# Expert routing in a diffusion block: where the shift is added, how the gather operand is split, how prefix sums are taken, when the residual is transposed

## The edit

The shift is no longer added to every token by GpSimd before the split; it goes through a small tensor in memory into `shift_pk` and is added to the gathered columns by VectorE (`take_gathered`, which was on ScalarE). ScalarE writes the first bf16 part straight from PSUM, VectorE makes the remainder from PSUM in one instruction (`rest_of`, placed between the routing's instructions), ScalarE makes the second part and GpSimd all 8 third parts. The prefix sums over the four groups of tokens are accumulated by PE in `bank[7]`. PE no longer broadcasts the shift to rows. The residual is transposed by PE after the loop, and VectorE reads it from PSUM. The table of the square root is loaded before the "wo" tiles are read. Some buffers move.

```diff
@@ -97,7 +97,10 @@
 
...
     for name, n, e in stages:
-        if name in ("BTr", "xTr", "mg2"):
+        if name in ("BTr", "xTr", "mg2", "xtok", "htok"):
+            continue
+        if name == "wo":
+            items += [("wo", i, "V") for i in range(8)] + [("htok", i, "V") for i in range(8)]
             continue
...
-        shift_row = ssd_small[:, 0:D]
-        h2tok = area(33280, NC_LAT, D)
+        shift_pk = ssd_small[:, 0:KT]
...
+        sh_scr = nc.dram_tensor("sh_scr", [D], f32, kind="Internal").ap()
...
+            pool.wait_ge(ada2_read, 1)
+            pool.dma_start(sh_scr.rearrange("(k p) -> p k", p=P), ada[:, 24:32, 0], allow_slow_non_contiguous=True).then_inc(sh_out, 16)
             low_weights("wo", 3, 8)
+            pool.wait_ge(sh_out, 16)
+            pool.dma_start(shift_pk, sh_scr.rearrange("(p k) -> p k", k=KT)).then_inc(sh_in, 16)
...
-            def add_shift(q):
-
-                i, half = q % 4, q // 4
-                pool.wait_ge(act_read, read_no[place[("htok", q)]][1])
-                g.tensor_tensor(by_row(h2tok, i, half), by_row(h2tok, i, half),
-                                shift_row.rearrange("p (b f) -> p b f", b=KT)[:, :, 64 * half:64 * half + 64], ALU.add
...
-            for q in range(8 + 1):
-                if q < 8:
-                    add_shift(q)
-                if q >= 1:
-                    i, half = (q - 1) % 4, (q - 1) // 4
-                    pool.wait_ge(split_hi, q)
-                    g.tensor_tensor(by_row(h2tok, i, half), by_row(h2tok, i, half), by_row(parts[0], i, half), ALU.subtract
-                                    ).then_inc(split_lo, 1)
-            for q in range(Q_POOL):
+            for q in range(8):
...
                 g.tensor_tensor(by_row(parts[2], i, half), by_row(h2tok, i, half), by_row(parts[1], i, half), ALU.subtract
...
@@ -1173,39 +1174,23 @@
...
-                        mm(bank[5][:, 0:WIDE], shift_col[:, k, :], w_route[:, k, :], start=k == 0, stop=k == KT - 1)
-                    for k in range(KT):
-                        ins = mm(bank[6 + k // 4][:, P * (k % 4):P * (k % 4) + P], shift_col[:, k, :], ident[:, :],
-                                 start=True, stop=True)
+                        ins = mm(bank[5][:, 0:WIDE], shift_col[:, k, :], w_route[:, k, :], start=k == 0, stop=k == KT - 1)
                     last_of(ins, shift_mm)
...
-            for q in range(4):
-                to_tokens("xtok", q, xl)
             last_of(route(KT - 1), route_mm)
-            for q in range(4, 6):
-                to_tokens("xtok", q, xl)
             pe.wait_ge(lgT_ok, 1)
-            pe.wait_ge(shift_ok, 3)
+            pe.wait_ge(shift_ok, 1)
...
-            for q in range(6, 8):
-                to_tokens("xtok", q, xl)
             for q in range(8):
                 to_tokens("htok", q, u2T)
 
             pe.wait_ge(member_ok, 1)
-            for j, w in enumerate((strict, ones[:, :])):
-                ins = mm(bank[7][:, P * j:P * j + P], w, both.rearrange("p i e -> p (i e)"), start=True, stop=True)
+            for i in range(NC_LAT):
+                for j in range(i + 1):
+                    mm(bank[7][:, NE * i:NE * i + NE], strict if j == i else ones[:, :], both[:, j, :], start=j == 0, stop=j == i)
+            for j in range(NC_LAT):
+                ins = mm(bank[7][:, P:P + NE], ones[:, :], both[:, j, :], start=j == 0, stop=j == NC_LAT - 1)
             last_of(ins, pos_mm)
             pe.wait_ge(split_ok, 8)
...
@@ -1256,6 +1241,12 @@
                                     ins = mm(bank[3 + half][BS * odd:BS * odd + BS, :], aT[:, f + odd, :],
                                              w[:, f + odd, 512 * half:512 * half + 512], start=f == 0, stop=f == DE // P - 2)
                         last_of(ins, y_mm)
+            pe.wait_ge(loop_end, 1)
+            for q in range(8):
+                i, half = q // 2, q % 2
+                for m in range(4):
+                    ins = tr(bank[q][:, P * m:P * m + P], xl[:, 4 * half + m, P * i:P * i + P], ident[:, :])
+                last_of(ins, xl_tr)
...
@@ -1499,11 +1490,8 @@
...
             for m in range(KT):
-                if m == 4:
-                    act.wait_ge(shift_mm, 1)
-                    for half in range(2):
-                        A(shift_row.rearrange("p (b f) -> p f b", b=KT)[:, 64 * half:64 * half + 64, :],
-                          bank[6 + half][:, :].rearrange("p (f b) -> p f b", b=KT), ACT.Copy).then_inc(shift_ok, 1)
+                if m == 0:
+                    A(ms[:, 12:13], eps[:, :], ACT.Sqrt)
...
@@ -1513,19 +1501,15 @@
...
-            for q in range(8 + 3):
+            for q in range(8 + 2):
                 if q < 8:
                     i, half = q % 4, q // 4
                     src = got("htok", q)
-                    A(by_row(h2tok, i, half).rearrange("p b f -> p f b"), src[:, :].rearrange("p (f b) -> p f b", b=KT),
-                      ACT.Copy, scale=ms[:, 8 + i:9 + i]).then_inc(act_read, 1)
-                if 1 <= q < 9:
-                    i, half = (q - 1) % 4, (q - 1) // 4
-                    act.wait_ge(shifted, q)
-                    A(by_row(parts[0], i, half), by_row(h2tok, i, half), ACT.Copy).then_inc(split_hi, 1)
-                if q >= 3:
-                    i, half = (q - 3) % 4, (q - 3) // 4
-                    act.wait_ge(split_lo, q - 2)
+                    A(by_row(parts[0], i, half).rearrange("p b f -> p f b"), src[:, :].rearrange("p (f b) -> p f b", b=KT),
+                      ACT.Copy, scale=ms[:, 8 + i:9 + i]).then_inc(split_hi, 1)
+                if q >= 2:
+                    i, half = (q - 2) % 4, (q - 2) // 4
+                    act.wait_ge(dve_read, read_no[place[("htok", q - 2)]][1])
                     A(by_row(parts[1], i, half), by_row(h2tok, i, half), ACT.Copy).then_inc(split_mid, 1)
...
-            def take_gathered(n, half):
-
-                act.wait_ge(gather_mm, n * 2 + (half + 1))
-                A(xg[:, 4 * half:4 * half + 4, :].rearrange("p k s -> p (k s)"), bank[(0, 5)[half]][:, 0:4 * BS],
-                  ACT.Copy).then_inc(xg_ok, 1)
-
-            for half in range(2):
-                take_gathered(0, half)
...
-                        for half in range(2):
-                            take_gathered(blk + 1, half)
...
@@ -2001,14 +1975,14 @@
...
-            for q in range(8):
-                i, half = q % 4, q // 4
-                src = got("xtok", q)
-                v.tensor_copy(xltok[:, i, 512 * half:512 * half + 512], src[:, :]).then_inc(dve_read, 1)
             dve.wait_ge(iota_ok, 1)
             X = AX.X
             link(v.tensor_scalar(rev, rowid[:, 0:8], -1.0, 8.0, ALU.mult, ALU.add))
             link(v.tensor_tensor(strict, triu[:, :], ident[:, :], ALU.subtract))
+            nt = SUBS - 1
+            link(v.tensor_scalar(thr[:, 0, :], rowid[:, 1:1 + nt], float(BS), None, ALU.mult))
+            link(v.tensor_copy(thr[:, 1:, :], thr[:, 0:1, :].to_broadcast([P, NE - 1, nt])))
+            link(v.memset(cumx[:, 0:1], 0.0))
...
+            def rest_of(q):
+
+                i, half = q % 4, q // 4
+                dve.wait_ge(split_hi, q + 1)
+                v.scalar_tensor_tensor(by_row(h2tok, i, half).rearrange("p b f -> p f b"),
+                                       bk(place[("htok", q)])[:, :].rearrange("p (f b) -> p f b", b=KT), ms[:, 8 + i:9 + i],
+                                       by_row(parts[0], i, half).rearrange("p b f -> p f b"), ALU.mult, ALU.subtract
+                                       ).then_inc(dve_read, 1)
+
             first_max(ghot, gmax, lg, 4)
+            rest_of(0)
             v.tensor_tensor(gsc, lg, gmax[:, :, None].to_broadcast([P, NC_LAT, 4]), ALU.subtract).then_inc(exp_pre, 1)
             link(v.tensor_tensor(lmul.rearrange("p (i g) x -> p i g x", i=NC_LAT), le.rearrange("p i (g x) -> p i g x", g=4),
                                  ghot[:, :, :, None].to_broadcast([P, NC_LAT, 4, 8]), ALU.mult))
             link(v.tensor_reduce(lsel, lmul.rearrange("p (i g) x -> p i x g", i=NC_LAT), X, ALU.add))
+            rest_of(1)
             first_max(hot[0], top[0], lsel, 8)
+            rest_of(2)
+            rest_of(3)
             link(v.scalar_tensor_tensor(lsel, hot[0], -BIG, lsel, ALU.mult, ALU.add))
             first_max(hot[1], top[1], lsel, 8)
+            rest_of(4)
...
-            for q in range(Q_POOL, 8):
-                i, half = q % 4, q // 4
-                dve.wait_ge(split_mid, q + 1)
-                v.tensor_tensor(by_row(parts[2], i, half), by_row(h2tok, i, half), by_row(parts[1], i, half), ALU.subtract
-                                ).then_inc(split_ok, 1)
-
+            for q in range(5, 8):
+                rest_of(q)
             dve.wait_ge(pos_mm, 1)
-            b7 = bank[7]
-            nt = SUBS - 1
-            v.tensor_copy(mtot, b7[:, P:2 * P].rearrange("p (i e) -> p i e", i=NC_LAT))
```

(110 more changed lines are left out.)

## What the kernel has to compute

```python
xl = xl + mod_l[2] * ol                                    # residual after the output projection
hl = modulate(rmsnorm(xl, g_norm_ffn), mod_l[3], mod_l[4]) # scaled, then shift mod_l[3] added
xl = xl + mod_l[5] * hier_moe(hl, ...)
return rmsnorm(xl, g_final)

def hier_moe(h, ...):
    lg = t @ w_rg + b_rg                     # 4 groups: softmax, best one
    le = (t @ w_re + b_re)[best group]       # 8 experts: best two
    weight = p_grp * softmax(top_v)
    # tokens sorted by expert, in padded blocks; start of each expert = cumsum of block counts
    a = silu(xblk @ w_gate[e]) * (xblk @ w_up[e])
    y = segment_sum((a @ w_down[e]) * weight)
```

## Baseline

| | us |
|---|---|
| median of 3 runs (lowest, highest) | 1714.0 (1713.04, 1716.18) |
| the profiled execution's own time | 1715.92 |
| its span in the trace | 1714.3 |

### Its profile

How to read it: one execution, slowest core, us unless ns; L and a number is a source line. 1 busy time by engine, 2 the same in 40 slices (tenths; PEclk the granted TensorE clock), 3 DMA queues, 4 the chain that set the end, 5 groups by cost and what they waited for, 6 DMA issues and landing times.

```text
span 1714.3 us, 25265 instructions
## 1 busy us (share of the span) xinstructions
PE 1549.9 (90%) x9869; PEld 1032.3 (60%) x9870; DVE 832.3 (49%) x1246; ACT 426.5 (25%) x837; POOL 590.1 (34%) x450
## 2 busy tenths in 40 slices
PE   4999996999999898889989989893999999999991
PEld 2688543678788785555778758672555544444441
DVE  2898404453446684447846954517333333323334
ACT  2432103443001123641300110024222222222222
POOL 2333204124643323336464454616122222222222
PEclk9999998999999998889989989996999999999996
DMA  9212512001221213319123312514999999999984
GB/s 328 99 49 99 148 49 86 13 1 50 98 99 50 100 50 148 128 69 338 64 89 131 140 38 92 218 44 129 377 430 429 429 429 429 428 429 429 429 362 155
DMA packets 66941, 329.95 MB, mean 192 GB/s; under 512 B 3868, under 2 KB 4236, under 8 KB 53824
## 3 DMA queue, kind: packets, MB, share of 16 engines
q1 hardware_dynamic: 58896, 294.66, 43.6%
q0 software_dynamic: 7568, 34.32, 5.8%
q10 hardware_dynamic: 416, 0.14, 0.0%
HBM read 311.98 MB, written 17.13 MB: 192 GB/s over the span
## 4 chain that ended last, share of the span: by engine, by line
PE 51%; issue 24%; DVE 9%; POOL 9%; DMA 4%; ACT 3%; SPq 1%; POOLq 0%; DVEq 0%; ACTq 0%
PE bank L899 33%; PE bank L943 5%; POOL arena L776 5%; PE bank L975 3%; PE bank L1047 3%; DMA arena<-in_w_ada_dram 2%; PE bank L962 2%; DVE arena L1972 1%; ACT arena L1457 1%; POOL y_scr L779 1%; PE bank L1069 1%; POOL ring_low L573 1%; DMA arena<-in_w_in_dram 1%; SPq L525 1%; PE bank L809 1%
## 5 line engine op out<-in xcount | busy, mean ns | idle before, releaser
L573 POOL TENSOR_TENSOR ring_low<-arena,w_high 128x1024 fp32r<-128x1024 f32 x104 | 263.8, 2541 | 381.9 <-DVE w_high L1583 363.1
L1239 PE MATMUL bank<-arena 128*64 128x512 f32 x1056 | 234.1, 593 | 7.1 <-DMA arena<-in_w_exp_up_dram 6.0
L899 PE MATMUL bank<-hT_low,w_high 128*128 128x512 f32 x576 | 225.8, 392 | 0.0
L1583 DVE CAST w_high<-arena 128x1024 fp32r<-128x1024 f32 x100 | 88.1, 889 | 187.9 <-PE bank L899 127.1
L1239 PEld LDWEIGHTS bank<-arena 128*64 128x64 f32 x1056 | 75.1, 137 | 160.0 <-issue 144.9
L899 PE MATMUL bank<-h_high,w_high 128*128 128x512 f32 x384 | 151.8, 395 | 0.6 <-DVE arena L1804 0.6
L899 PE MATMUL bank<-h_high,ring_low 128*128 128x512 f32 x384 | 150.3, 391 | 0.0
L1696 DVE SCALAR_TENSOR_TENSOR arena<-arena,vec 128x512 f32<-128x512 f32 (+1 forms) x156 | 133.5, 856 | 5.5
L1217 PEld LDWEIGHTS bank<-arena 128*128 128x128 bf16 x3264 | 104.3, 100 | 41.6 <-issue 41.6
L776 POOL TENSOR_TENSOR arena<-arena 64x1024 f32<-64x1024 f32 x33 | 77.7, 2355 | 139.4 <-DVE arena L2127 139.4
L899 PEld LDWEIGHTS bank<-hT_low,w_high 128*128 128x128 f32 x576 | 109.3, 190 | 22.1 <-issue 0.2
(11 more groups left out here) (406 smaller groups left out, 2717.8 us busy)
## 6 DMA issues: line engine op xcount, KB each, us to landing
arena<-in_w_exp_gate_dram SPq DMA_DIRECT2D x32, 2048.0 KB, 17.1
arena<-in_w_exp_up_dram SPq DMA_DIRECT2D x32, 2048.0 KB, 19.9
arena<-in_w_exp_down_dram SPq DMA_DIRECT2D x32, 2048.0 KB, 18.1
arena<-in_w_in_dram SPq DMA_DIRECT2D x22, 2048.0 KB, 7.8
arena<-in_w_ada_dram SPq DMA_DIRECT2D x12, 2048.0 KB, 9.0
y_scr<-arena POOLq DMA_DIRECT2D x49, 256.0 KB, 7.9
arena<-in_w_branch_dram SPq DMA_DIRECT2D x6, 2048.0 KB, 7.9
arena<-a_scr POOLq DMA_DIRECT2D x4, 2048.0 KB, 9.3
```

Source lines behind the costliest of these rows:

```text
L573: g.tensor_tensor(raw_tile(u, ring_low), raw_tile(u), hi_slot(u).bitcast(f32), ALU.subtract).then_inc(w_lo, 1)
L899: ins = mm(bk(gi)[:, 0:n_tok], a[:, k, :], b, start=k + j == 0, stop=(k, j) == (KT - 1, 2))
L1239: ins = mm(bank[1 + j][at:at + BS, :], xg[:, k, :], w[:, k, :], start=k < 2, stop=k >= KT - 2)
L1583: v.tensor_copy(hi_slot(u), raw_tile(u)).then_inc(w_hi, 1)
```

## A guess before measuring

It took PE to bound the expert loop, the weight stream close behind, with the loop starting at the one-hot matrix. 1714.0 - 11 (saved before the loop) + 0.7 (tail) = 1703.7, say 1704 us, range 1698 to 1709.5.

## On the chip

Run time stayed within half a per cent, down by 0.29%.

| | us |
|---|---|
| median after, 11 runs (lowest, highest) | 1710.62 (1708.42, 1714.04) |
| median before beside them, 11 runs | 1716.18 (1713.04, 1718.91) |
| ratio after to before, 95% interval | 0.9971 (0.9962 to 0.9981) |
| profiled execution after, own time and span | 1709.64, 1708.0 |

The account below looks back on a forecast made before the run.

Parts of the forecast that it names:

- The path: Between the last "wo" tile and the one-hot matrix: what is saved there moves the whole expert loop and the end forward.
- From the reciprocal to membership: Routing stretch: membership 14 us after the reciprocal instead of 17, one-hot matrix about 24.5 instead of 33, 8.5 us less.
- GpSimd loses 16 of its 24 passes: Routing: GpSimd drops 16 of 24 passes and starts later, while VectorE gets eight remainders of about 1.1 us each.
- Small VectorE instructions cost 1.2 us beside GpSimd and 0.2 alone: Routing: the router's small instructions take 0.2 us alone, about 1.2 us beside GpSimd's additions and subtractions.
- New prefix sums: Before the one-hot matrix: 28 short PE instructions, about 5 us against 1.2; then VectorE about 5 us against 10.
- The broadcast of the shift gone: Before PE's clock falls, ahead of the routing: dropping the shift's broadcast saves about 1.8 us of PE's chain.
- Residual transposes gone, table of the square root loaded early: Ahead of the routing: the reciprocal that opens it comes about 2.7 us sooner.
- No change in the loop, 0.7 us more in the tail: Loop: taking columns on VectorE changes nothing; tail: the 1.28 us addition becomes two PSUM halves, about 0.7 us more.
- The rival: Expert loop: columns arrive late, PE waits 0.5 us in each of 33 blocks, 16 us lost, 1720 us; slower: 0.06.
- The 2 us taken off: Sum of savings up to the loop: about 12 us stated, 11 taken, since contention may take some.

## Afterwards

### Why the prediction was wrong: a price left out of the sum

The main cause of the measured outcome: the split of the tokens no longer waits for GpSimd, but for ScalarE. Its copy of a 128x512 tile from PSUM took 1.12 us when it wrote f32 in scattered order, and 2.55 us when the change made it write bf16 in that order, for each of 8 tiles. With only the order of that copy turned round, the copy took 0.68 us, the stretch from the reciprocal (the start of the routing) to the one-hot matrix (the start of the expert loop) 24.65 us instead of 29.12, and the kernel 1703.49 us instead of 1710.62 (ratio to before 0.9930, against 0.9971). A smaller second cause lies ahead of the routing: the small store that carries the shift to memory delays a load that PE waits for, by 2.6 us of the path on average over five profiles.

- *The path: what is saved ahead of the one-hot matrix moves the whole loop and the end.* Right. The matrix came 6.7 us sooner, the last block 7.0 us, the last instruction 6.3 us.
- *From the reciprocal to membership (the experts of every token known) 14 us instead of 17, to the one-hot matrix 24.5 us instead of 33.* This step failed. It had terms for GpSimd, VectorE and PE and none for ScalarE. Measured were 15.6 and 29.1 us, 3.7 us less than before where 8.5 were forecast. With ScalarE's copies in the other order the same stretch took 13.7 and 24.65 us, so the other terms, taken together, were of the right size; the missing one was 4.5 us. At the old price of 1.12 us, with 0.63 for the second part, 8 tiles would have been 14 us of ScalarE; they took 23.4.
- *GpSimd loses 16 of its 24 passes.* Misread: VectorE made two of the third parts in the kernel before, so GpSimd had 22 passes (8 additions, 8 subtractions, 6 third parts) and loses 14.
- *Small VectorE instructions cost 1.2 us beside GpSimd and 0.2 alone.* Right for the kernel before: leaving out GpSimd's 8 additions alone brought membership from 17.1 to 9.4 us and the one-hot matrix from 32.85 to 28.14. In the changed kernel hardly: with GpSimd's remaining passes cut to an eighth of their columns, membership came 0.1 us sooner and the matrix 1.3 us. The Trainium skill, "SBUF — State Buffer", "Who interferes with whom", has VectorE and GpSimd lock a shared pair of ports for a whole instruction when VectorE has two SBUF inputs and GpSimd reads SBUF too. The traces agree: a 128x32 product took 1.19 us beside GpSimd in the kernel before, and 0.19 in the changed one while GpSimd stood idle.
- *New prefix sums: 5 us on PE instead of 1.2, in exchange for VectorE's additions.* PE took 6.2 us, hidden behind ScalarE. Putting the old sums back moved the one-hot matrix 1.9 us later; with ScalarE's copies reordered it cost nothing (24.24 against 24.65 us).
- *The broadcast of the shift gone: 1.8 us less of PE's chain.* This step failed too: it gave the transfer that replaces the broadcast no price. The output projection ("wo") ended 0.3 us sooner. The store of 1024 elements of 4 bytes was issued right behind the load of the router's bias, which then landed after 14.5 us instead of 10.6, and PE waited 1.0 us for it. With the store moved behind GpSimd's preparation of the projection's weights, the bias took 10.7 us, PE waited for nothing, and the stretch from the first modulation addition to expert 1's load was 1.5 us shorter than before (59.11 to 57.61). In five profiles with the store in its place that stretch took 57.59 to 64.00 us, 60.16 on average, so that on average the 1.8 us were not only lost, but 1.0 us given away. The two longest had waits of 2.7 and 3.7 us, behind which PE's granted clock fell.
- *Residual transposes gone, table of the square root loaded early: the reciprocal 2.7 us sooner.* Right: from the last "wo" tile to it 7.55 us passed before and 4.93 after, 2.6 less.
- *No change in the loop, 0.7 us more in the tail.* Right: one-hot matrix to last block 489.2 us before and 488.9 after; tail 30.6 and 31.3 us. The tail's number is in part luck: the halves from PSUM cost four times 0.13 us (1.41 for the two instead of 1.28), and the other 0.3 or so from longer waits for the gathered rows (14.8 us instead of 14.5 ahead of the first two additions of the residual), which the prediction did not have. The rival, that taking columns on VectorE makes PE wait in each of 33 blocks, did not happen: PE's wait for weights went from 6.0 to 7.4 us, and no wait on the taken columns stands there but one of 1.5 us ahead of the first block, where 1.1 us had stood.

The prediction's own sums don't close. Its terms 1.8, 2.7 and 8.5 us are 13.0, where it says 12 and takes 11; and 14, 5 and 5 us are 24, where it says 24.5. The 2 us taken off brought its number nearer to the measured one and stood for neither cause.

The sum by what was measured: 2.9 us to the reciprocal, 3.7 us to the one-hot matrix and 0.3 us to the end of the loop are 7.0 us with rounding; less 0.7 us in the tail this gives 6.3 us in the two traces, and 5 us by the ratio of all runs. An estimate of the difference: in PE's wait for the bias the changed kernel's trace was a lucky one, with 58.71 us in that stretch against 60.16 on average, so 4.9 us would be left of the 6.3; no run shows this by itself. Why this wait varies from 0 to 3.7 us between executions of the same code there was not tried.

### What to carry to other kernels

When work moves between engines, write down the new load of every engine in the stretch, also of one that seems to lose work: the slowest of four sets the pace, and here it was the one that wasn't summed. When a fused instruction changes the type of what it writes, don't take its price from a row with the old type; and try the loop order that writes in runs and reads scattered. A tiny store with 4-byte pieces isn't free where a load that PE needs is under way, and a wait in the middle of dense PE work can cost more than its length, as the granted clock may fall behind it.

### What the runs showed of the hardware

- ScalarE, 128x512 from PSUM: f32 written with a stride of 128 elements 1.12 us, bf16 written with that stride 2.55 us, bf16 written in runs of 64 with PSUM read at a stride of 8 elements 0.68 us; from SBUF to bf16, both in runs, 0.61 to 0.63 us. So, taken against this last row, the scattered read from PSUM cost ScalarE about 0.06 us and the scattered bf16 write about 1.9 us. The Trainium skill, "SBUF — State Buffer", "Door 1: The DMA port swizzle", lets accesses stride for free up to 4 fp32 or 8 bf16 elements; both writes lie beyond that, which by this rule would charge both, and measured is a copy that takes more than twice as long with bf16 as with f32.
- VectorE wrote its f32 remainder with the stride of 128, with one PSUM and one bf16 input, in 1.09 to 1.16 us.
- With a 4 KB store in 4-byte pieces issued behind it, a 16 KB load landed after 14.3 to 16.9 us in four of five profiles and after 10.6 us in the fifth, while loads of 6 MB ran; without the store there it landed after 10.6 to 10.7 us in all three.
- PE waits of 2.7 and 3.7 us in the output projection, at full clock before, were followed by a granted clock of 0.66 and 0.56 from 1115 to 1120 us, and the stretch grew by 4.3 and 6.4 us against the one without a wait; waits of 1.0 us left the clock at 1.00, and the stretch grew by 1.0 and 1.1 us.
